# First norm of a two-block transformer: its first weight slab multiplied with un-normed scaled tiles while the modulation slabs load

## The edit

The first norm joins the norms that multiply their first weight slab with un-normed tiles. The modulation slabs are reordered: the eight scale slabs first, then the eight shift slabs. The residual is loaded ahead of all of them (it came after six), and the first weight slab after six modulation slabs (it came after all 16). TensorE turns the two scale units when the eight scale slabs are done, and takes one tile's raw product after each of the shift slabs 9 to 14; the product of the seventh tile, the shift's product and the last tile's come after the last turn. ScalarE makes the raw high parts behind the reciprocal root, VectorE the raw low parts and four scaled tiles before it adds the shifts. The first slab's low part moves from VectorE to GpSimd, and the load of the conditioning rows, their Silu and the first modulation products beside the feed-forward come later.

```diff
@@ -105,7 +105,7 @@
 FIRST_MODS = MOD_BATCHES[0][1]
-SLABS_BEFORE_X = 6
+FIRST_WEIGHT_AFTER = 5
 SLABS = [("mods", MOD_BATCHES[0][1]), ffn_stage(0), ("even_in", 21), ("even_out", KT), ffn_stage(1), ffn_stage(2),
@@ -124,7 +124,7 @@
-    return 0 if stage.startswith("ffn_out") or stage in ("ffn_in0", "odd_out") else 2 if stage.endswith("_out") else 1
+    return 0 if stage.startswith("ffn_out") or stage == "odd_out" else 2 if stage.endswith("_out") else 1
@@ -142,14 +142,15 @@
 FFN_BATCHES = (1, 3, 5)
-MODS_OF_NORM = (1, 2, 3, 4, 4, 5, 6, 6)
+MODS_OF_NORM = (2, 3, 4, 5, 5, 6, 7, 7)
 HALF_NORM, HALF_FFN, HALF_RESIDUALS = 5, 3, (1, 3)
-RAW_NORMS, RAW_FIRST = (1, 2, 3, 4, 6, 7), 2
+RAW_NORMS, RAW_FIRST = (0, 1, 2, 3, 4, 6, 7), 2
+SCALED_AHEAD = 4
 RAW_STAGES = tuple(NORM_STAGES[n] for n in RAW_NORMS)
...
@@ -395,9 +406,16 @@
+        def slot_count(n):
+
+            if n == FIRST_MODS:
+                return 16 * (FIRST_WEIGHT_AFTER // RING + 2)
+            later = n % RING == 0 and FIRST_WEIGHT_AFTER < n < FIRST_MODS
+            return 16 * (n // RING + 1 + later)
+
-            full = 16 * (n // RING + 1)
+            full = slot_count(n)
             pe.wait_ge(slot_full[n % RING], full if i is None else i * (16 * per // RING) + full)
@@ -511,7 +529,7 @@
             bank = NORMS[n][3]
-            pe.wait_ge(scaled, scaled_count(n, 1) + 1)
+            pe.wait_ge(scaled, scaled_count(n, last_ahead_of_shift(n)) + 1)
             for half in range(2):
@@ -606,13 +624,13 @@
-        MOD_BANKS, TURN_BANK = (4, 5), 7
+        MOD_BANKS, TURN_BANKS = (4, 5), (7, 6)
+        FIRST_SUM = NORMS[0][0], NORMS[0][3], NORMS[0][4]
+
                 u, s = divmod(n, UNIT)
-                if n == FIRST_MODS - UNIT:
-                    norm_tensor(pe, 0)
                 w = take(pe, n)
@@ -623,16 +641,27 @@
                 mm.then_inc(slab_done, 1)
-                if u and s == UNIT - 1:
-                    first_turns_tensor(pe, u - 1)
-            first_turns_tensor(pe, FIRST_MODS // UNIT - 1)
+                if n == 2 * UNIT - 1:
+                    first_turns_tensor(pe, 0)
+                    sum_added(pe, *FIRST_SUM)
+                    sum_last(pe, *FIRST_SUM)
+                    first_turns_tensor(pe, 1)
+                if n == FIRST_MODS - 3:
+                    first_turns_tensor(pe, 2)
+                if 2 * UNIT < n < FIRST_MODS - 1:
+                    raw_product(pe, 0, (n - 2 * UNIT - 1,))
+            first_turns_tensor(pe, 3)
+            shift_product(pe, 0)
+            raw_product(pe, 0, (KT - 2,))
+            turn_shift(pe, 0)
+            raw_product(pe, 0, (KT - 1,))
             for j in range(UNIT):
-                c = 2 * UNIT * u + 2 * j
-                mm = pe.matmul(pb[TURN_BANK][:, c:c + 2], MOD_ROWS[u % 2][:, j % 2 * P:j % 2 * P + P],
+                c = 2 * UNIT * (u % 2) + 2 * j
+                mm = pe.matmul(pb[TURN_BANKS[u // 2]][:, c:c + 2], MOD_ROWS[u % 2][:, j % 2 * P:j % 2 * P + P],
                                V("sel", 2 * (j // 2), 2), start=True, stop=True)
@@ -643,11 +672,17 @@
-        def first_mods_vector(dve):
-            dve.wait_ge(mod_turned, FIRST_MODS // UNIT)
-            parts = pb[TURN_BANK][:, 0:2 * FIRST_MODS].rearrange("p (m s) -> p m s", s=2)
-            dve.tensor_tensor(MODS[:, 0:FIRST_MODS, :], parts, along(V("bmod0", 0, FIRST_MODS), 2), ALU.add)
-            mods_vector(dve, 0)
+        def first_mods_vector(dve, half):
+
+            dve.wait_ge(mod_turned, 2 * half + 2)
+            parts = pb[TURN_BANKS[half]][:, 0:2 * KT].rearrange("p (m s) -> p m s", s=2)
+            lo = NORMS[0][1 if half else 2]
+            dve.tensor_tensor(MODS[:, lo:lo + KT, :], parts, along(V("bmod0", lo, KT), 2), ALU.add)
+            dve.drain()
+            if not half:
+                dve.tensor_scalar(MODS[:, lo:lo + KT, :], MODS[:, lo:lo + KT, :], 1.0, None, ALU.add)
+                dve.drain()
+            dve.sem_inc(mods_ready, 1)
...
@@ -701,7 +736,7 @@
             if kt == 0:
-                act.wait_ge(mods_ready, MODS_OF_NORM[n])
+                act.wait_ge(mods_ready, MODS_OF_NORM[n] if n else 1)
             for s, p, q in segments(cols):
...
@@ -758,20 +792,22 @@
                 act.preload_act_table_set(LN_EXP)
-                if n == 0:
-                    first_mods_scalar(act, (0,))
-                    inputs_scalar(act)
+                inputs_scalar(act)
                 for kt in range(KT):
                     square_tile(act, place, cols, kt, x_ready, x0)
-                if n == 0:
-                    first_mods_scalar(act, (1, 2))
+                first_mods_scalar(act, (0,))
+                first_split_scalar(act, stage, 0)
+                first_mods_scalar(act, (1,))
             else:
             if n == 0:
+                for kt in range(KT):
+                    if kt == 3:
+                        first_mods_scalar(act, (2,))
+                    raw_hi(act, 0, kt)
                 first_mods_scalar(act, (3,))
-                first_split_scalar(act, stage, 0)
                 first_split_scalar(act, stage, 1)
@@ -791,7 +827,7 @@
                     ins.then_inc(modulated, 1)
-                if n == 0 and kt == SPLITS_BEHIND[1]:
+                if n == 0 and kt == 0:
                     first_split_scalar(act, stage, 2)
@@ -839,7 +875,10 @@
             if n == 0:
-                first_mods_vector(dve)
+                first_mods_vector(dve, 0)
+                dve.wait_ge(summed, 1)
+                for kt in range(KT):
+                    raw_lo(dve, 0, kt)
             elif n != 6:
@@ -847,17 +886,25 @@
+
+            def scaled_tile(kt):
+                for s, p, q in segments(cols):
+                    ins = dve.scalar_tensor_tensor(out=NORMED[:, kt, p:q], in0=X[:, kt, p:q],
+                                                   scalar=MODS[:, scale + kt, s:s + 1], in1=pb[bank + 1][:, p:q],
+                                                   op0=ALU.mult, op1=ALU.mult)
+                ins.then_inc(scaled, 1)
+
+            ahead = SCALED_AHEAD if n == 0 else 0
+            for kt in range(ahead):
+                scaled_tile(kt)
+            if n == 0:
+                first_mods_vector(dve, 1)
+                first_splits_vector(dve, stage, (1,))
             for kt in range(KT + 1):
-                if kt < KT:
-                    for s, p, q in segments(cols):
-                        ins = dve.scalar_tensor_tensor(out=NORMED[:, kt, p:q], in0=X[:, kt, p:q],
-                                                       scalar=MODS[:, scale + kt, s:s + 1], in1=pb[bank + 1][:, p:q],
-                                                       op0=ALU.mult, op1=ALU.mult)
-                    ins.then_inc(scaled, 1)
-                if kt == 0 and n == 0:
-                    first_splits_vector(dve, stage, (0,))
-                if kt == 1 and n in RAW_NORMS:
-                    dve.wait_ge(summed, raw_read(n, RAW_FIRST))
+                if ahead <= kt < KT:
+                    scaled_tile(kt)
+                if kt == (0 if ahead else 1) and n in RAW_NORMS:
+                    dve.wait_ge(summed, raw_read(n, raw_before_shift(n)))
                     dve.tensor_copy(RAW_OUT[:, 0:TC], pb[bank + 2][:, 0:TC]).then_inc(scaled, 1)
@@ -867,8 +914,8 @@
                     ins.then_inc(input_split[0], 1)
-                if n == 0 and kt - 1 in SPLITS_BEHIND:
-                    first_splits_vector(dve, stage, (1 + SPLITS_BEHIND.index(kt - 1),))
+                if n == 0 and kt == 1:
+                    first_splits_vector(dve, stage, (2,))
             if n in RAW_NORMS:
@@ -1343,7 +1390,7 @@
                         split_hi(act, ffn_place(f, k + ahead), n + each * k + ahead, D, i, 4 * each)
-                    if first and k == 2 and f and mods_beside(f):
+                    if first and k == 2 and mods_beside(f):
                         condition_scalar(act, f)
@@ -1363,8 +1410,6 @@
             act.preload_act_table(ACT.Silu)
-            if f == 0:
-                condition_scalar(act, f)
             for who in range(2):
@@ -1409,9 +1454,9 @@
                     if mods_beside(f):
-                        if first and k == (2 if f else 0):
+                        if first and k == 2:
                             dve.wait_ge(cond_ready, f + 1)
-                        for q in (((), (), (0, 1), (2, 3))[k] if first and f else (k,)):
+                        for q in (((), (), (0, 1), (2, 3))[k] if first else (k,)):
                             mod_product(dve, n + 2 * q + 3, q, i, 8)
@@ -3666,10 +3711,8 @@
             add_squares_gpsimd(pool, NORMS[0][0], NORMS[0][4])
-            pool.wait_ge(slab_done, FIRST_MODS)
-            pool.dma_start(EXTRA[:, :, :], condrows[:, 0, :]).then_inc(cond_loaded, 16)
             first_splits_gpsimd(pool, "ffn_in0")
-            norm_gpsimd(pool, 0)
+            norm_gpsimd(pool, 0, 0)
             pool.wait_ge(slab_done, FIRST_MODS + 2)
@@ -3722,6 +3765,7 @@
```

(26 more changed lines are left out.)

## What the kernel has to compute

```python
def rms_norm(x, gain=None):
    xf = x.astype(jnp.float32)
    y = xf * lax.rsqrt(jnp.mean(xf * xf, axis=-1, keepdims=True) + EPS)
    ...

def modulate(h, shift, scale):
    return h * (1.0 + scale) + shift

def swiglu(h, w_in, w_out):
    gate, up = jnp.split(h @ w_in, 2, axis=-1)
    return (jax.nn.silu(gate) * up) @ w_out

def first_block(x, c, ctx, c_ctx, w_mod, b_mod, ffn_in, ffn_out, ...):
    ...
    silu_c = jax.nn.silu(c)
    silu_cc = jax.nn.silu(c_ctx)
    for l in range(DEPTH):
        ...
        m_lat = (silu_c @ w_mod[l] + b_mod[l]).reshape(Bsz, N_MOD, 1, D)
        m_ctx = (silu_cc @ w_mod[l] + b_mod[l]).reshape(N_MOD, D)
        x = x + 0.5 * m_lat[:, 2] * swiglu(modulate(rms_norm(x), m_lat[:, 0], m_lat[:, 1]), ffn_in[l, 0], ffn_out[l, 0])
        ctx = ctx + 0.5 * m_ctx[2] * swiglu(modulate(rms_norm(ctx), m_ctx[0], m_ctx[1]), ffn_in[l, 0], ffn_out[l, 0])
        ...
```

## Where the time went without the edit

| | before |
|---|---|
| three runs, median (lowest to highest) | 2491.78 us (2486.28 to 2492.4) |
| the profiled execution, its own time | 2487.92 us |
| span of the profile | 2486.1 us |
| mean granted TensorE clock | 0.994 |
| busy over the span: TensorE, VectorE, ScalarE, GpSimd | 96%, 69%, 43%, 15% |
| chain that ended last: TensorE, VectorE, issue, ScalarE, DMA | 83%, 8%, 3%, 3%, 1% |

### Profiler output for the unedited kernel

The page is one execution under the profiler, slowest core; times in us unless marked ns, Lnnn a source line. Parts: engine busy times, 40 slices in busy tenths (PEclk is TensorE's granted clock), DMA queues, the critical chain, the costliest instruction groups (busy, mean ns, idle before and its releaser), DMA issues.

```text
span 2486.1 us, 45211 instructions
## 1 busy us (share of the span) xinstructions
PE 2385.2 (96%) x17410; PEld 1922.4 (77%) x17410; DVE 1712.9 (69%) x2826; ACT 1062.8 (43%) x1748; POOL 380.5 (15%) x350
## 2 busy tenths in 40 slices
PE   6999999998888999999999999989999999999998
PEld 4888888866776878888788888767888885678877
DVE  3877787666565787778887763687777324776666
ACT  4232224356444622322523222475556334656354
POOL 2000001022444200000100001101002711211052
PEclk9999999999999999999999999999999999999999
DMA  7655663210000365566465553315564222113311
GB/s 294 225 194 191 194 201 125 93 39 3 4 4 19 104 215 194 192 194 203 144 216 193 191 176 99 109 38 161 186 184 138 90 97 91 31 52 128 117 45 52
DMA packets 89012, 324.76 MB, mean 131 GB/s; under 512 B 9888, under 2 KB 11040, under 8 KB 88096
## 3 DMA queue, kind: packets, MB, share of 16 engines
q1 hardware_dynamic: 86768, 310.15, 38.3%
q0 software_dynamic: 2096, 12.55, 1.5%
HBM read 321.49 MB, written 1.18 MB: 130 GB/s over the span
## 4 chain that ended last, share of the span: by engine, by line
PE 83%; DVE 8%; issue 3%; ACT 3%; DMA 1%; DVEq 1%; POOLq 0%; POOL 0%; ACTq 0%; SPq 0%
PE bank L522 20%; PE bank L523 20%; PE bank L524 20%; PE bank L532 5%; PE bank L533 3%; PE bank L1519 1%; DVE row_statistics L1577 1%; PE bank L1548 1%; PE bank L1530 1%; DMA projections<-stream_k 1%; DVE weights_hi_lo L427 1%; DVE work L1602 1%; PE bank L2414 1%; PE bank L1969 1%; PE bank L531 1%
## 5 line engine op out<-in xcount | busy, mean ns | idle before, releaser
L422 ACT ACTIVATE weights_hi_lo<-weight_ring 128x1024 fp32r<-128x1024 f32 (+1 forms) x338 | 352.2, 1042 | 992.0 <-PE bank L524 933.9
L522 PE MATMUL bank<-input_hi,weights_hi_lo 128*128 128x512 f32 (+1 forms) x1688 | 643.2, 381 | 12.3 <-DVE input_lo L866 4.5
L427 DVE TENSOR_TENSOR weights_hi_lo<-weight_ring,weights_hi_lo 128x1024 fp32r<-128x1024 f32 (+1 forms) x333 | 403.4, 1211 | 351.4 <-ACT weights_hi_lo L422 349.8
L523 PE MATMUL bank<-input_lo,weights_hi_lo 128*128 128x512 f32 (+1 forms) x1688 | 639.8, 379 | 0.0
L524 PE MATMUL bank<-input_hi,weights_hi_lo 128*128 128x512 f32 (+1 forms) x1688 | 639.5, 379 | 0.0
L522 PEld LDWEIGHTS bank<-input_hi,weights_hi_lo 128*128 128x128 f32 x1688 | 318.8, 189 | 79.0 <-issue 16.0
L524 PEld LDWEIGHTS bank<-input_hi,weights_hi_lo 128*128 128x128 f32 x1688 | 318.8, 189 | 59.6
L523 PEld LDWEIGHTS bank<-input_lo,weights_hi_lo 128*128 128x128 f32 x1688 | 318.8, 189 | 59.3 <-issue 0.7
L806 POOL TENSOR_TENSOR work<-work 128x512 f32<-128x512 f32 (+1 forms) x48 | 68.4, 1426 | 1225.2 <-ACT work L691 1224.3
L598 DVE CUSTOM_DVE_ANT_0 work<-weight_ring,extra_tiles 128x1024 f32<-128x1024 f32 x176 | 224.5, 1275 | 35.8 <-issue 13.2
L522 PE MATMUL bank<-hidden_hi_lo,weights_hi_lo 128*128 128x512 f32 x632 | 246.8, 390 | 0.0
(11 more groups left out here) (598 smaller groups left out, 3725.2 us busy)
## 6 DMA issues: line engine op xcount, KB each, us to landing
weight_ring<-stream_k SPq DMA_DIRECT2D x481, 512.0 KB, 3.4
weight_ring<-stream_f SPq DMA_DIRECT2D x64, 448.0 KB, 3.4
weight_ring<-stream_f SPq DMA_DIRECT2D x32, 512.0 KB, 3.7
projections<-stream_k SPq DMA_DIRECT2D x14, 512.0 KB, 6.5
extra_tiles<-condrows POOLq DMA_DIRECT2D x3, 1024.0 KB, 8.2
constants<-consts POOLq DMA_DIRECT2D x1, 2112.5 KB, 8.3
residual_stream<-xin SPq DMA_DIRECT2D x1, 2048.0 KB, 10.4
work<-nabias POOLq DMA_DIRECT2D x1, 2048.0 KB, 9.3
```

The source lines that it names most:

```text
L422: act.activation(split_place(place)[:, 0, 0:words], w[:, 0:words], ACT.Copy).then_inc(hi_ready, 1)
L427: eng.tensor_tensor(split_place(place)[:, 1, 0:words], ring[:, n % RING, 0:words], split_place(place)[:, 0, 0:words].bitcast(F32), ALU.sub ...
L522: pe.matmul(out, weights[:, 0, w], x_hi, start=first, stop=False)
L523: pe.matmul(out, weights[:, 0, w], x_lo, start=False, stop=False)
```

## Measured

The edit hardly moved the run time (+0.34%).

The changed kernel takes 2,500.4 us (median of 7 runs, 2,495.04 to 2,502.97) against 2,491.37 us for the kernel before (7 runs). The ratio is 1.0034, 95% interval [1.0023, 1.0045]: 0.34% slower, about 8.5 us. Its profiled execution took 2,500.84 us with a span of 2,498.8 us and a mean granted clock of 0.989.

A forecast was written before the change was run, and what follows sets the result against it. DMA loads were taken to bound the kernel until about 33 us, and a full TensorE from the feed-forward's products on. 5.4 gained minus 2 lost, some cold clock left, gave about -3.5 us: 2,487.5 us, range 2,481 to 2,494.

The forecast's parts named there:

- comes only 2 us later: Start of the feed-forward's pairs: first paired product at about 41.5 us instead of 39.54, 2 us lost, part of it DMA's.
- the gain: Full TensorE stretch of the feed-forward: one slab's product, 24 matmuls of 512 columns at 0.225 us, leaves it, 5.4 us.
- the step that failed: Modulation loading, until about 33 us: a slab's product done before the wait ends comes off the kernel's end, 5.4 us.
- a way to the other side: Before the pairs: last raw tiles, scaled tiles and turns queue, pairs near 47 us, cold clock, about 2,496 us; slower 0.07.
- ScalarE's eight raw tiles: ScalarE before the last modulation copy: two halves of 0.50 us each, 8 us from about 26 us, ending near 34 us.
- VectorE's four scaled tiles: VectorE ahead of the second modulation sum: four scaled tiles at 0.87 us each, 3.5 us.
- up to 2 us from a TensorE that stays at 2.4 GHz: TensorE at 40 to 52 us, at 0.82 of its clock before: staying warm returns up to about 2 us more.
- The price of loading the first weight slab ahead of ten modulation slabs: DMA during the modulation loads: the early 0.52 MB slab at 366 GB/s gives back 1.4 us.

## Review

### Why the prediction was wrong

**What was forecast, and what came.** The forecast was 2,487.5 us, some 4 us faster: a slab's product (5.4 us) leaves the full stretch of the feed-forward, and the first paired product (below: the start of the pairs, in which each normed tile is multiplied with two weight slabs) comes only 2 us later. The kernel became 0.34% slower (about 8.5 us), because the first paired product came 12.2 us later, at 51.77 instead of 39.54 us, and the feed-forward lost another 2.8 us. With the 5.4 us gained that makes the 9.7 us by which the steady part of the feed-forward, from its fifth gate product on, started late in the trace.

**Right: the gain.** The feed-forward does run nine slabs of paired products where it ran ten before the fifth gate product (219 matmuls on record instead of 241), at 5.4 us a slab.

**The main cause, and the step that failed: the raw products had no wait to fill.** The prediction took it that the first slab's products, done while the modulation slabs load, cost nothing. But they need the scale modulation, and the first one could start only at 32.63 us, when the kernel before had already begun to multiply its last modulation slab:

```profile
32.49 0.64 PE L623 MATMUL bank<-work,projections 128*32 128x256 f32 x8 [0.44 <-DMA work<-stream_k]
```

From then on TensorE, which took them in the order of its program, did six raw products and six shift slabs in turns until 45.47 us. So the last modulation turn ended at 47.0 us instead of 35.0: 12.0 of the 12.2 us. The prediction added up ScalarE's and VectorE's work in this stretch and left TensorE's own out. It had named a way to the other side, with a chance of 0.07 for a slower kernel: raw tiles, scaled tiles and turns queue in series, the pairs start near 47 us and the kernel takes about 2,496 us. That is the kind of loss that came, but larger, since TensorE's raw products stood in that queue too.

**The other orders tried did not hide them.** With the raw products behind the last turn, that turn came 7.2 us earlier, but six products then stood in a row behind it, and the pairs started 2.8 us earlier. With the sums of squares moved ahead as well, the pairs started at 48.41 us. The last turn ended at 39.5 us, still 4.4 us later than before, and from there to the pairs it took 9.0 us instead of 4.5: the row took 5.8 us (its first seven matmuls 0.43 us apart, the last ones 0.23), and the shift's part with the last two raw products 3.3 us. The work had been moved from one part of the path to another, with a longer tail.

**Late start.** The scale was ready only at 30.2 us, since the two sums of squares stood between the two scale turns on TensorE (25.23 to 28.83 us) and the reciprocal root ahead of the raw tiles on ScalarE. With the sums moved to where TensorE waited for a slab, the raw products started at 28.86 us and the pairs 3.1 us earlier, at a ratio of 1.0013 instead of 1.0034 to the kernel before. This and the order of the products are two handles on the same delay: undone together they gained 3.4 us at the pairs, and not 6.

**Sizes that were wrong.** ScalarE's eight raw tiles were to be done near 34 us. They began at 30.68 us and stopped for 4.75 us in the middle, because the third modulation copy (L673) waited for a slab that stood behind raw products on TensorE:

```profile
30.68 2.49 ACT L741 ACTIVATE input_hi<-residual_stream,modulation 128x256 fp32r<-128x256 f32 x6
37.92 0.38 ACT L673 ACTIVATE projections<-bank 128x256 f32<-128x256 f32 x1 [4.75 <-PE bank L641]
```

VectorE's four scaled tiles ahead of the second sum were charged 3.5 us. They cost nothing, since they ended as the last turn did (47.0 us):

```profile
43.81 3.21 DVE L892 SCALAR_TENSOR_TENSOR work<-residual_stream,modulation,bank 128x256 f32<-128x256 f32 x8
```

**The clock gave nothing back.** The prediction hoped for up to 2 us from a TensorE that stays at 2.4 GHz. Busy us of TensorE, weight loads and the other engines from 33 to 52 us, then the granted clock, before and after:

```profile
33.00:52.00 19.00, 14.47 (x64) 11.53 (x61) 13.65 (x29) 14.66 (x26) 5.96 (x5) 0.82 0.58 210
```

```profile
33.00:52.00 19.00, 17.19 (x109) 9.58 (x109) 13.12 (x29) 10.49 (x24) 1.26 (x1) 0.77 0.31 102
```

In two more profiles, of kernels that differ only behind the first paired product, the clock of this stretch was 0.91 and 0.87. The last modulation turn started at 45.98, 45.87 and 45.88 us in the three all the same; the pairs, behind it, started at 51.77, 50.62 and 52.80 us. With twelve matmuls added, that nothing reads, the clock was 1.00, the last turn started at 44.90 us and the pairs at 49.75 us, 0.9 us earlier than the earliest of the three and 3.1 us earlier than the latest. With twelve of the raw products' matmuls left out it was 0.50, and the pairs started at 53.81 us, 1.0 us later than the latest. So by these profiles the clock's part in the 12.2 us is estimated at 1 to 3 us, and a clock of 1.00 does not bring the last turn back to 33 us. TensorE's busy time says little here: it was 17.19 us in the changed kernel and 14.47 us in the kernel before, while the weight loads were busy for 9.58 us after 11.53. The Trainium skill says, in "Trainium Kernel Development and Optimization", section Performance Expectations, that busy time of matmuls is a bad metric for how close a kernel is to its limit, and that of weight loads a good one. The trace agrees: the changed kernel, which was the slower one, has the longer busy time and the shorter weight loads.

**Not foreseen: the stop in the feed-forward.** The conditioning row shares its memory with the first slab's split and is now loaded only when that has been used: its load was issued at 52.43 us instead of 33.47. So VectorE's modulation products come late (from 68.41 us instead of 53.68) and in a crowd, and TensorE waited 1.92 us for a weight split behind them, then ran nine matmuls at the low clock. With these products cut to an eighth, the stretch from the first paired product to the steady part took 51.81 us instead of 54.99, and the stop was gone, though the time was the same (1.0033 after 1.0034). With the products spread over the turn as before the change, TensorE stopped for 4.10 us instead, so spreading them is no cure while the row comes late. With short products and an earlier start TensorE still stopped for 2.24 us, for a slab whose load was issued late and took 10.1 us, beside a load of constants; with the same start and the products at full length the steady part came no later (4.00 us after the kernel before, and 4.03 with short ones). So the crowd of products is shown as the cause of this stop in the changed kernel's own timing, and not as a price that holds for other timings.

**What stays open.** The price of loading the first weight slab ahead of ten modulation slabs (1.4 us by the forecast) was not measured by itself. With the raw products behind the last turn, the last modulation slab's load was issued at 28.9 us and took 5.1 us, so it landed near 34.0 us, where the kernel before had it at 32.5 (issued at 26.84, 5.62 us): 1.5 us later, which fits. With that order and the early sums, the steady part still began 4.0 us late, and how that divides between this load, the longer tail and the feed-forward was not taken apart. With added matmuls and short products on top it also began 4.0 us late in the trace, but the kernel took 0.9988 of the time before; this is not explained. Loading the conditioning row earlier was not tried, as its memory is in use then.

### What to carry to other kernels

Before work is put into a wait, find when its inputs are ready and compare that with the end of the wait: here the inputs came at 31 to 32 us into a wait that ended at 33. Then add up the work of every engine in the stretch, the one whose work is moved first: where an engine takes its work in order, the early work stands ahead of whatever the end was waiting for (here the last turn, 12.0 us later). Look also at what the moved work keeps occupied (a buffer shared with a later load, a slot of the ring), since what comes late for that can cost a second time further on.

### What the runs showed of the hardware

TensorE's granted clock and its busy share went apart. In the kernel with twelve of the raw products' matmuls left out it was busy for 17.03 of the 19 us from 33 to 52 us at a granted clock of 0.50 (1.2 GHz). Before that and for most of it it did modulation matmuls of 32 weight columns, turns of two columns and one matmul of 512 columns for each slab. In the kernel with twelve matmuls added it was busy for 17.99 us at 1.00 (2.4 GHz); there five matmuls of 512 columns stood in a row from 31.91 us, ahead of raw products 0.23 us apart. The Trainium skill, in "TensorE: Matmul & The Clock Gate", section "HAM oscillation — how this bites in real kernels", tells of the clock falling where TensorE waits for loads. The trace with matmuls left out shows a clock that stayed low without such waits: none of TensorE's in those 19 us was longer than 0.56 us.

The same program up to the first paired product started it at 50.62, 51.77 and 52.80 us in three profiles. In the earliest the six raw matmuls ahead of it and those of the pairs stood 0.23 us apart (2.4 GHz), in the latest 0.43 us (1.2 GHz); the last turn ahead of them had started within 0.11 us in all three.
